# Two-layer hybrid decoder step: in an expert's down projection, the last ten row blocks move the weights past the activations

## The chip, the cores and the metric

One core of a Trainium2 chip runs the whole step as one program. The metric is the device time of one execution in microseconds (us). The kernel before was timed three times: median 1563.74 us, from 1562.69 to 1567.34 us. All data are 32-bit floats.

## What is computed

The step is a two-layer decoder for 272 prompt positions (16 meta tokens and 256 tokens) and 64 sample positions, 336 tokens in all. Each layer has a mixer (a state-space branch beside sliding-window attention) and a feed-forward part. The feed-forward part of layer 0 is one dense SwiGLU. That of layer 1 is a mixture of eight SwiGLU experts, of which each token (meta tokens left out) uses two:

```python
def swiglu(h, wg, wu, wd):
    return (jax.nn.silu(h @ wg) * (h @ wu)) @ wd
...
    logits = (hf @ w_router).astype(jnp.float32)
    top_v, top_i = lax.top_k(logits, TOP_K)
    gates = jax.nn.softmax(top_v, axis=-1)
...
    def one_block(args):
        xe, e = args
        return swiglu(xe, wg[e], wu[e], wd[e])
```

Model width is 1024, the hidden width of an expert 2816. Gate and up weights of an expert are 1024 x 2816 each, its down weights `wd` 2816 x 1024. The change concerns `@ wd` alone.

## The kernel before, in words

The program writes out the instructions of each engine by hand and orders them with semaphores. The last half of it is the expert stage. Eight experts are taken one after the other, and the rows (tokens) of an expert lie along the free dimension: `ROWS_AT` gives room for 108, 78, 112, 82, 100, 86, 90 and 96 rows, in that order (sum 752).

**Weights.** An expert's weights come as 33 slabs of 1 MB through a ring of 11 slots in SBUF: 22 slabs of gate and up, then 11 of the down weights, each with two row blocks of 128 x 1024. SyncE issues the load of a slab (L487) as soon as the slab 11 before it is free; TensorE counts `slab_free` up with the first matmul behind a slab's last one (`owed`, `pay`). TensorE waits for the arrival of each slab before its first use (`slab_here`).

**Gate and up** (`expert_pass` of TensorE, L1328). Weights are stationary, in pieces of 128 x 64, and the activations (128 x rows) move. The two 64-column halves of a 128-column piece go to the two halves of the array and of the PSUM partitions and run side by side. The 22 blocks of the hidden width are worked in six groups. ScalarE takes SiLU of the gate part (L1664), VectorE multiplies (L2195) into `hid`, whose layout is hidden width on partitions, rows along the free dimension. Groups alternate between banks 3 and 4 and banks 2 and 7.

**Down** (L1350). For each row block f from 0 to 21, eight column pieces c with two halves each: the weights 128 x 64 are stationary, `hid[:, f, :]` (128 x rows) moves, and the result is transposed (model width on partitions), in banks 5 and 6. A matmul of 32-bit floats stands as two records of matmul and two of weight load in the trace, so a row block has 32 records of each, a slab 64.

**The end of a pass.** ScalarE (L1666) and VectorE (L2203) copy banks 5 and 6 to `yT`. Meanwhile TensorE turns the gathered rows of the next expert (`turn_rows`, L1299). It then waits for `yT` and turns it back with eight transposes (L1364, one record each) into banks 2 and 7, which ScalarE (L1670) and VectorE (L2207) copy to `ytok`; GpSimd stores that (L648). After the eighth expert six matmuls (L1376) put its rows into token order.

Behind that stage a second pass for crowded experts exists in the program, under a condition that these inputs do not meet.

Of the kernel before, what the change touches and what calls it, by code (L numbers as in the profile page):

```python
# [38 lines left out]
FC = FF // 128  # L39
# [7 lines left out]
RANK_AT = (0, 7, 1, 6, 2, 5, 4, 3)  # L47
ROWS_AT = tuple(ROWS_OF_RANK[r] for r in RANK_AT)
FIRST_KEY = 4096.0
EPS = 1e-6  # L50
NEG = -1e30
PAST = 2048
# [100 lines left out]
GROUP = 4  # L153
WIDE = 4 * (FC // GROUP)
GROUPS = -(-FC // GROUP)
# [51 lines left out]
def hymba_step(nc, a, o):  # L207
# [10 lines left out]
    with scope:  # L218
# [6 lines left out]
        bank = [scope.enter_context(nc.psum_tensor(f"bank{i}", [128, 512], F32)) for i in range(8)]  # L225
# [23 lines left out]
        ident, halves, turn, cosT, sinT, iota = (C(x) for x in ("ident", "halves", "turn", "cos", "sin", "iota"))  # L249
# [93 lines left out]
        yT = arena[:, 10864:10864 + DK * SLOTS]  # L343
# [82 lines left out]
        gu_psum, silu_ready, hid_ready, down_psum = sem("gu_psum"), sem("silu_ready"), sem("hid_ready"), sem("down_psum")  # L426
# [254 lines left out]
        def _(pe):  # L681
            mm = nc.tensor.matmul
            owed = [0]

            def pay(ins):

                if owed[0]:
                    ins.then_inc(slab_free, 1)
                    owed[0] -= 1
                return ins  # L690
# [24 lines left out]
            for k in range(DK):  # L715
                if k >= 4:
                    pe.wait_ge(xT_ready, k - 3)
                for i, (t0, n) in enumerate(TILES):
                    ins = nc.tensor.transpose(bank[1 + k % 4][:, t0:t0 + n], xtok_in[0:n, i, 128 * k:128 * k + 128], ident[0:n, 0:n])
# [4 lines left out]
            for l in range(LAYERS):  # L724
# [5 lines left out]
                for k in range(DK):  # L730
                    ins = nc.tensor.transpose(bank[1][:, 24 * k:24 * k + 24], conv_rows[0:24, 128 * k:128 * k + 128], ident[0:24, 0:24])
# [17 lines left out]
                for i, (t0, n) in enumerate(TILES):  # L749
                    for k in range(DK):  # L750
                        if i == 0:
                            pe.wait_ge(hn_ready, 8 * 2 * l + k + 1)
                        ins = mm(bank[1][0:n, 136 * i:136 * i + 136], hnT[:, k, t0:t0 + n], vdt[:, k, :], start=(k == 0), stop=(k == DK - 1))  # L753
# [5 lines left out]
                for c in range(4):  # L759
                    if c >= 2:  # L760
                        pe.wait_ge(proj_dve, 7 * l + (2 if c == 2 else 3))
                    for k in range(DK):
# [3 lines left out]
                        for g in range(2):  # L766
                            ins = mm(bank[1 + (2 + c) % 4][64 * g:64 * g + 64, 0:NT], w[:, 256 * g + 64 * c:256 * g + 64 * c + 64], hnT[:, k, :], start=(k == 0), stop=(k == DK - 1))  # L767
# [360 lines left out]
                for i in range(2):  # L1128
                    pe.wait_ge(tok_ready, 5 * l + 3 + i)
                    for c in range(4):  # L1130
                        ins = nc.tensor.transpose(bank[(1, 7)[i]][:, 128 * c:128 * c + 128], ytile[i][:, 128 * c:128 * c + 128], ident)
# [142 lines left out]
            for i in range(3):  # L1274
                n = TILES[i][1]
                ins = mm(bank[3][:, 0:8], ones[0:n, :], m[0:n, i, :], start=(i == 0), stop=(i == 2))
# [28 lines left out]
            def expert_pass(k, rows, rows_next, first=False):  # L1305

                pe.wait_ge(xg_ready, 2 * k + 2)
                xg = xg_[:, 0:DK * rows].rearrange("p (k s) -> p k s", k=DK)
                hid = hid_[:, 0:FC * rows].rearrange("p (f s) -> p f s", f=FC)
                for g in range(GROUPS):  # L1310
                    nf = min(GROUP, FC - GROUP * g)
                    if g >= 2:
                        pe.wait_ge(hid_ready, k * GROUPS + (FC + g - 1))
                    elif g == 1 and not first:
                        pe.wait_ge(ytok_ready, 2 * k)
                    for w in range(2):
                        into = bank[((3, 4), (2, 7))[g % 2][w]]
                        held = [4 * g + 2 * w, 4 * g + 2 * w + 1] if nf == GROUP else [WIDE + w]
                        for j in held:
                            which, k0, nk, c0, cols = gu_slab(j)  # L1320
                            s = (MOE0 + j) % RING
                            pe.wait_ge(slab_here[s], k * (16 * FFN_SLABS // RING) + (fixed_seen[s] + 16 * (j // RING + 1)))
                            weights = slots[s].rearrange("p (k n) -> p k n", k=nk)
                            for fi in range(nf):
                                for c in range(nk):
                                    for half in range(2):
                                        part, col = slice(64 * half, 64 * half + 64), 128 * fi + 64 * half
                                        ins = mm(into[part, rows * fi:rows * fi + rows], weights[:, c, col:col + 64], xg[:, k0 + c, :],  # L1328
                                                 start=(k0 + c == 0 and fi == 0), stop=(k0 + c == DK - 1), skip_group_check=True)
                                    if fi < nf - 1 or c < nk - 1:  # L1330
                                        pay(ins)
                            owed[0] += 1
                        ins.then_inc(gu_psum, 1)
                if first:
                    pe.wait_ge(last_picked, 1)
                    for i, (t0, n) in enumerate(TILES):
                        ins = nc.tensor.transpose(bank[0][0:ROWS_AT[-1], t0:t0 + n], last_pick[0:n, i, 0:ROWS_AT[-1]], ident[0:n, 0:n])
                    ins.then_inc(last_psum, 1)
                for f in range(FC):
                    j = GU_SLABS + f // 2  # L1340
                    s = (MOE0 + j) % RING
                    if f % 2 == 0:
                        pe.wait_ge(slab_here[s], k * (16 * FFN_SLABS // RING) + (fixed_seen[s] + 16 * (j // RING + 1)))
                    if f % GROUP == 0:
                        pe.wait_ge(hid_ready, k * GROUPS + (FC + f // GROUP + 1))
                    weights = slots[s].rearrange("p (r n) -> p r n", r=2)[:, f % 2, :]
                    for c in range(DK):
                        for half in range(2):
                            part, col = slice(64 * half, 64 * half + 64), 128 * c + 64 * half
                            ins = mm(bank[5 + c // 4][part, rows * (c % 4):rows * (c % 4) + rows], weights[:, col:col + 64], hid[:, f, :],  # L1350
                                     start=(f == 0 and c % 4 == 0), stop=(f == FC - 1), skip_group_check=True)
                        if f == FC - 1 and c % 4 == 3:
                            ins.then_inc(yT_psum, 1)
                        elif c < DK - 1:
                            pay(ins)
                    owed[0] += f % 2
                if first:
                    pe.wait_ge(last_ready, 1)
                if rows_next:
                    turn_rows(k, rows_next)  # L1360
                pe.wait_ge(ytok_free, k + 1)
                pe.wait_ge(yT_ready, 2 * k + 2)
                for c in range(DK):
                    ins = nc.tensor.transpose(bank[(2, 7)[c // 4]][0:rows, 128 * (c % 4):128 * (c % 4) + 128], yT[:, rows * c:rows * c + rows], ident)  # L1364
                    if c % 4 == 3:
                        ins.then_inc(y_psum, 1)
                    else:
                        pay(ins)
                assert owed[0] == 0
# [906 lines left out]
```

## Time and profile before

| | us |
|---|---|
| median of three runs | 1563.74 |
| lowest and highest | 1562.69, 1567.34 |
| the profiled execution: its time | 1569.43 |
| the profiled execution: its span | 1567.7 |
| TensorE matmuls busy (PE), of the span | 1461.3 |
| TensorE weight loads busy (PEld) | 1212.6 |
| VectorE (DVE) busy | 282.6 |
| ScalarE (ACT) busy | 203.5 |
| GpSimd (POOL) busy | 130.3 |

The trace is of one execution. PE is the matmuls, PEld the weight loads, which overlap them. "Granted clock" is the share of TensorE's full clock (2.4 GHz) that it was given; its other level is 1.2 GHz. An idle time "<-issue" is one in which the engine waited for no semaphore that the trace shows. The queue called "instruction" brings the program's own instructions to the engines. Times of day in the views are us from the start of the span.

### The profile page before, as it was taken

What the parts mean: (1) busy time and instruction counts of PE and PEld (TensorE: products, weight loads), DVE (VectorE), ACT (ScalarE), POOL (GpSimd) and SP (SyncE); (2) the same over time, 40 slices, a digit from 0 to 9 for tenths busy, and PEclk for the clock granted to TensorE, in tenths of its full rate; (3) what the DMA queues carried; (4) which work ended last, traced back from release to release, by engine and by line L of the source; (5) the groups of instructions that cost most, each with busy time, mean ns of one, the idle gap of its engine ahead of it and who ended that gap; (6) DMA issues with size and microseconds to landing.
All of it is one profiled execution on the core that took longest, in us unless ns stands there. A gap on an engine that the chain in (4) does not pass through costs nothing.

```text
span 1567.7 us, 44059 instructions
## 1 busy us (share of the span) xinstructions
PE 1461.3 (93%) x20574; PEld 1212.6 (77%) x20574; DVE 282.6 (18%) x705; ACT 203.5 (13%) x530; POOL 130.3 (8%) x200
## 2 busy tenths in 40 slices
PE   6999999999999999999999889997899988888987
PEld 5667666666666667767998889997799978888986
DVE  2354720000000245464100000000000000000012
ACT  1245410000000024532000000000000000000000
POOL 3221116000000011111100000000000000000010
PEclk9999999999999999999999999999999999999999
DMA  9933338993323523342899999999999999999991
GB/s 249 254 114 106 110 112 286 364 320 127 123 82 119 137 85 91 95 132 94 285 396 379 360 366 349 346 340 352 349 352 361 383 352 364 334 358 346 355 375 62
DMA packets 197689, 398.49 MB, mean 254 GB/s; under 512 B 11922, under 2 KB 67866, under 8 KB 197344
## 3 DMA queue, kind: packets, MB, share of 16 engines
q1 hardware_dynamic: 180720, 346.38, 64.3%
q0 software_dynamic: 15216, 46.34, 9.3%
q8 instruction: 164, 2.69, 0.7%
q10 hardware_dynamic: 1568, 2.91, 0.7%
q14 instruction: 21, 0.17, 0.0%
HBM read 360.00 MB, written 37.57 MB: 254 GB/s over the span
## 4 chain that ended last, share of the span: by engine, by line
PE 91%; issue 5%; DVE 2%; DMA 1%; ACT 0%; SPq 0%; ACTq 0%; DVEq 0%
PE bank L1328 30%; PE bank L1350 15%; PE bank L1233 13%; PE bank L784 7%; PE bank L1250 6%; PE bank L767 2%; PE bank L1097 2%; PE bank L1080 2%; PE bank L753 1%; PE bank L1052 1%; PE bank L1064 1%; PE bank L738 1%; PE bank L707 1%; DMA arena<-in_x_sample 1%; PE bank L1364 1%
## 5 line engine op out<-in xcount | busy, mean ns | idle before, releaser
L1328 PE MATMUL bank<-arena,ring 128*64 128x108 f32 (+7 forms) x11264 | 478.2, 247 | 51.7 <-issue 51.4
L1328 PEld LDWEIGHTS bank<-arena,ring 128*64 128x64 f32 x11264 | 467.9, 138 | 62.0 <-issue 61.1
L1350 PE MATMUL bank<-arena,ring 128*64 128x108 f32 (+7 forms) x5632 | 242.4, 249 | 27.5 <-issue 27.5
L1350 PEld LDWEIGHTS bank<-arena,ring 128*64 128x64 f32 x5632 | 236.9, 140 | 32.1 <-issue 31.9
L1233 PE MATMUL bank<-hnT,ring 128*128 128x336 f32 x704 | 199.1, 446 | 1.8 <-DVE hnT L1712 1.8
L1233 PEld LDWEIGHTS bank<-hnT,ring 128*128 128x128 f32 x704 | 133.8, 190 | 67.1 <-issue 2.3
L784 PE MATMUL bank<-hnT,ring 128*128 128x336 f32 x384 | 120.1, 458 | 0.0
L2195 DVE TENSOR_TENSOR arena<-arena,bank 128x432 f32<-128x432 f32 (+15 forms) x48 | 24.6, 513 | 469.5 <-PE bank L1328 469.4
L1250 PE MATMUL bank<-arena,ring 128*128 128x336 f32 x352 | 99.6, 446 | 0.0
L784 PEld LDWEIGHTS bank<-hnT,ring 128*128 128x128 f32 x384 | 70.8, 193 | 35.0 <-issue 7.0
L1250 PEld LDWEIGHTS bank<-arena,ring 128*128 128x128 f32 x352 | 67.0, 190 | 32.5
L1664 ACT ACTIVATE arena<-bank 128x432 f32<-128x432 f32 (+15 forms) x48 | 22.0, 458 | 487.0 <-PE bank L1328 487.0
L648 POOL DMA_DIRECT2D y_rows<-arena x7 | 3.7, 534 | 677.8 <-DVE arena L2207 677.8
L2203 DVE COPY arena<-bank 128x432 f32<-128x432 f32 (+7 forms) x8 | 4.4, 550 | 252.1 <-PE bank L1350 252.1
L2069 DVE TENSOR_TENSOR arena<-arena,bank 128x336 f32<-128x336 f32 x22 | 11.1, 504 | 185.4 <-PE bank L1233 185.4
L1666 ACT ACTIVATE arena<-bank 128x432 f32<-128x432 f32 (+7 forms) x8 | 3.9, 484 | 280.3 <-PE bank L1350 280.3
L1080 PE MATMUL bank<-hnT,ring 128*128 128x336 f32 x128 | 39.3, 453 | 0.0
L1097 PE MATMUL bank<-hnT,ring 128*128 128x336 f32 x128 | 36.8, 447 | 0.0
L767 PE MATMUL bank<-hnT,ring 128*64 128x336 f32 x256 | 36.6, 447 | 0.0
L533 POOL TENSOR_TENSOR arena<-arena 128x336 f32<-128x336 f32 x15 | 13.4, 894 | 251.8 <-ACT arena L1435 251.4
L1649 ACT ACTIVATE arena<-bank 128x336 f32<-128x336 f32 x22 | 9.9, 450 | 184.6 <-PE bank L1233 184.6
L1435 ACT ACTIVATE arena<-xT 128x336 f32<-128x336 f32 x32 | 15.5, 483 | 141.9 <-DVE xT L2072 98.9
(387 smaller groups left out, 1071.2 us busy)
## 6 DMA issues: line engine op xcount, KB each, us to landing
ring<-in_moe_w_gate SPq DMA_DIRECT2D x88, 1024.0 KB, 7.6
ring<-in_moe_w_up SPq DMA_DIRECT2D x88, 1024.0 KB, 7.5
ring<-in_moe_w_down SPq DMA_DIRECT2D x88, 1024.0 KB, 6.8
ring<-in_w_in SPq DMA_DIRECT2D x16, 1024.0 KB, 6.8
ring<-in_w_gate SPq DMA_DIRECT2D x11, 1024.0 KB, 10.4
ring<-in_w_up SPq DMA_DIRECT2D x11, 1024.0 KB, 15.8
xg_rows<-arena POOLq DMA_DIRECT2D x1, 11200.0 KB, 48.5
y_rows<-arena POOLq DMA_DIRECT2D x1, 11200.0 KB, 89.4
```

What stands on the lines that cost most here:

```text
L707: i = mm(bank[0][:, 0:NT], ones[:, :], squares[n][:, k, :], start=(k == 0), stop=(k == DK - 1))
L738: ins = mm(out, w[:, k, c0:c0 + 128], hnT[:, k, :], start=(k == 0), stop=(k == DK - 1))
L767: ins = mm(bank[1 + (2 + c) % 4][64 * g:64 * g + 64, 0:NT], w[:, 256 * g + 64 * c:256 * g + 64 * c + 64], hnT[:, k, :], start=(k == 0), st ...
L784: ins = mm(bank[1 + j % 2][:, 0:NT], sl(4 + j // 2)[:, k, 128 * (j % 2):128 * (j % 2) + 128], hnT[:, k, :], start=(k == 0), stop=(k == DK ...
L1080: ins = mm(bank[where][:, 0:NT], w[:, k, 128 * (i % 4):128 * (i % 4) + 128], mixT[:, 4 + k, :], start=(k == 0), stop=(k == 3))
L1097: ins = mm(bank[where][:, 0:NT], w[:, k, 128 * (i % 4):128 * (i % 4) + 128], mixT[:, k, :], start=(k == 0), stop=(k == 3))
L1233: ins = mm(bank[1 + 2 * w + f % 2][:, 0:NT], s[:, k, 128 * (f % 2):128 * (f % 2) + 128], hnT[:, k, :], start=(k == 0), stop=(k == DK - 1))
L1250: ins = mm(bank[(5, 6, 7, 1)[i]][:, 0:NT], s[:, 128 * i:128 * i + 128], hidT[:, f, :], start=(f == 0), stop=(f == FC - 1))
L1328: ins = mm(into[part, rows * fi:rows * fi + rows], weights[:, c, col:col + 64], xg[:, k0 + c, :], start=(k0 + c == 0 and fi == 0), stop=(k ...
L1350: ins = mm(bank[5 + c // 4][part, rows * (c % 4):rows * (c % 4) + rows], weights[:, col:col + 64], hid[:, f, :], start=(f == 0 and c % 4 = ...
L1664: f(gsil[g % 2][:, 0:nf * rows], bank[(3, 2)[g % 2]][:, 0:nf * rows], ACT.Silu).then_inc(silu_ready, 1)
L2195: v.tensor_tensor(hid_[:, GROUP * rows * g:GROUP * rows * g + nf * rows], gsil[g % 2][:, 0:nf * rows], bank[(4, 7)[g % 2]][:, 0:nf * rows] ...
```

## The change

The weights of row blocks 0 to 11 are used as before. For row blocks 12 to 21 the roles are exchanged: `hid[:, f, :]` (128 x rows) is stationary, and the weights move, 512 columns at a time, so that the result comes with rows on partitions, straight into banks 2 and 7. One wait, for all groups of `hid`, stands ahead of block 12. Banks 5 and 6 are complete after block 11 and are copied to `yT` then. The eight transposes of `yT` become matmuls against the identity that add into banks 2 and 7.

```diff
+STILL = 12
...
-                    if f % GROUP == 0:
+                    if f % GROUP == 0 and f < STILL:
                         pe.wait_ge(hid_ready, k * GROUPS + (FC + f // GROUP + 1))
                     weights = slots[s].rearrange("p (r n) -> p r n", r=2)[:, f % 2, :]
+                    if f >= STILL:
+                        if f == STILL:
+                            pe.wait_ge(hid_ready, k * GROUPS + (FC + GROUPS))
+                        for half in range(2):
+                            ins = mm(bank[(2, 7)[half]][0:rows, :], hid[:, f, :], weights[:, 512 * half:512 * half + 512], start=(f == STILL), stop=False, skip_group_check=True)
+                            if half == 0:
+                                pay(ins)
+                        owed[0] += f % 2
+                        continue
                     for c in range(DK):
                         for half in range(2):
                             part, col = slice(64 * half, 64 * half + 64), 128 * c + 64 * half
                             ins = mm(bank[5 + c // 4][part, rows * (c % 4):rows * (c % 4) + rows], weights[:, col:col + 64], hid[:, f, :],
-                                     start=(f == 0 and c % 4 == 0), stop=(f == FC - 1), skip_group_check=True)
-                        if f == FC - 1 and c % 4 == 3:
+                                     start=(f == 0 and c % 4 == 0), stop=(f == STILL - 1), skip_group_check=True)
+                        if f == STILL - 1 and c % 4 == 3:
                             ins.then_inc(yT_psum, 1)
...
                 for c in range(DK):
-                    ins = nc.tensor.transpose(bank[(2, 7)[c // 4]][0:rows, 128 * (c % 4):128 * (c % 4) + 128], yT[:, rows * c:rows * c + rows], ident)
+                    ins = mm(bank[(2, 7)[c // 4]][0:rows, 128 * (c % 4):128 * (c % 4) + 128], yT[:, rows * c:rows * c + rows], ident, start=False, stop=(c % 4 == 3), skip_group_check=True)
                     if c % 4 == 3:
                         ins.then_inc(y_psum, 1)
```

## Rows read from the trace of the kernel before

**Rows 1.** The page: the chain that ended last, and the two costliest matmul groups.

```profile
PE 91%; issue 5%; DVE 2%; DMA 1%; ACT 0%; SPq 0%; ACTq 0%; DVEq 0%
...
L1328 PE MATMUL bank<-arena,ring 128*64 128x108 f32 (+7 forms) x11264 | 478.2, 247 | 51.7 <-issue 51.4
...
L1350 PE MATMUL bank<-arena,ring 128*64 128x108 f32 (+7 forms) x5632 | 242.4, 249 | 27.5 <-issue 27.5
```

**Rows 2.** Windows, one per expert: stretch, length, busy time of each engine, clock, DMA.

```profile
core 0: us, PE busy (x) PEld busy (x) DVE busy (x) ACT busy (x) POOL busy (x), PEclk, DMA share, GB/s
...
848.47:946.76 98.29, 81.05 (x2130) 78.62 (x2129) 4.51 (x9) 4.03 (x10) 0.60 (x1) 0.95 1.02 365
946.76:1051.90 105.14, 104.03 (x2129) 102.87 (x2129) 5.30 (x9) 4.65 (x10) 0.55 (x1) 1.00 1.00 345
...
sum 811.44, PE 732.02 PEld 715.40 DVE 49.34 ACT 33.75 POOL 15.18; mean PE 91.50 PEld 89.43 DVE 6.17 ACT 4.22 POOL 1.90
```

**Rows 3.** Timeline of TensorE, three experts: start, length, records, idle before.

```profile
856.49 4.57 PE L1328 MATMUL bank<-arena,ring 128*64 128x78 f32 x128 [1.49 <-issue]
862.18 4.57 PE L1328 MATMUL bank<-arena,ring 128*64 128x78 f32 x128 [1.12 <-issue]
867.55 4.57 PE L1328 MATMUL bank<-arena,ring 128*64 128x78 f32 x127 [0.81 <-issue]
872.97 4.58 PE L1328 MATMUL bank<-arena,ring 128*64 128x78 f32 x128 [0.85 <-issue]
881.36 11.49 PE L1328 MATMUL bank<-arena,ring 128*64 128x78 f32 x256 [3.81 <-issue]
...
1016.15 33.95 PE L1350 MATMUL bank<-arena,ring 128*64 128x112 f32 x703
...
1531.17 23.73 PE L1350 MATMUL bank<-arena,ring 128*64 128x96 f32 x529 [2.14 <-issue]
```

**Rows 4.** DMA view of the expert stage, 745 to 1557 us: the instruction queue.

```profile
q8 instruction: 134, 2.20, 1.1%
```

**Rows 5.** SyncE's queue, its longest waits: us in total, times, longest.

```profile
SPq L487 <- PE bank L1328: 431.5, 164, 16.8
SPq L487 <- PE bank L1350: 188.8, 78, 6.1
```

**Rows 6.** Windows on row blocks 12 to 21 of the down projection, one per expert.

```profile
1034.42:1049.89 15.47, 15.47 (x327) 15.47 (x322) 0.00 (x0) 0.52 (x1) 0.00 (x0) 1.00 1.01 345
...
1334.70:1352.00 17.30, 14.12 (x328) 13.77 (x323) 0.00 (x0) 0.39 (x1) 0.00 (x0) 0.90 0.94 318
...
1541.37:1554.71 13.34, 13.34 (x327) 13.34 (x323) 0.00 (x0) 0.44 (x1) 0.00 (x0) 1.00 0.02 4
sum 119.45, PE 108.93 PEld 106.81 DVE 0.00 ACT 3.48 POOL 0.00; mean PE 13.62 PEld 13.35 DVE 0.00 ACT 0.43 POOL 0.00
```

**Rows 7.** Groups by line, TensorE's matmuls: records, busy us, mean ns, idle before.

```profile
L1233 PE MATMUL bank<-hnT,ring 128*128 128x336 f32 x704 | 199.1, 446 | 1.8 <-DVE hnT L1712 1.8
...
L1364 PE MATMUL bank<-const,arena 128*108 128x128 f32 (+7 forms) x64 | 8.4, 274 | 1.0 <-DVE arena L2203 0.7
```

**Rows 8.** Timeline of all engines at the end, 1554 to 1568 us.

```profile
1554.93 0.56 DVE L2203 COPY arena<-bank 128x384 f32<-128x384 f32 x1 [21.15 <-PE bank L1350]
...
1555.64 1.05 PE L1364 MATMUL bank<-const,arena 128*96 128x128 f32 x8 [0.74 <-DVE arena L2203]
...
1557.47 5.42 PE L1376 MATMUL bank<-arena 96*128 96x512 f32 x12 [0.78 <-DVE arena L2207]
```

**Rows 9.** Timeline of TensorE ahead of the stage: 24 matmuls, moving 108 columns.

```profile
738.19 6.38 PE L1288 MATMUL bank<-arena 128*128 128x108 f32 x48
```

**Rows 10.** Windows from 1531 to 1557 us, when the last weights are in.

```profile
1531.00:1536.00 5.00, 4.83 (x76) 4.83 (x78) 2.71 (x3) 0.00 (x0) 0.00 (x0) 0.66 0.09 34
1536.00:1557.00 21.00, 19.95 (x467) 19.53 (x461) 0.83 (x2) 1.08 (x2) 0.00 (x0) 1.00 0.01 3
```

**Rows 11.** DMA view of 1536 to 1557 us.

```profile
q8 instruction: 4, 0.07, 1.3%
```

## The prediction

> **What bounds the kernel now.** I read the page first. The chain that ended last is 91% matmuls, and its next largest part is 5% "issue", time in which TensorE waited for no semaphore; almost all of that stands before the matmuls of gate and up (51.4 us) and of down (27.5 us) [rows 1]. So TensorE sets the time, and something that is no semaphore holds it up for about 79 us. The windows by expert say where: the eight passes take 811.4 us with 732.0 us of matmuls, and the 78-row expert idles 17.2 us of its 98.3 where the 112-row expert idles 1.1 of 105.1 [rows 2].
>
> The timeline shows the form of the gaps. In the 78-row expert TensorE runs 128 matmul records, 4.57 us, stands still for 0.8 to 3.8 us, and runs 128 again; the down projection of the 112-row expert runs 703 records, 34 us, without a gap [rows 3]. With its weight load each record is two instructions, so a gap comes every 256 instructions. The instruction queue moved 134 packets and 2.20 MB in this stage, 16.4 KB each [rows 4], and the stage has 8 x 2130 records of matmul [rows 2] and as many loads, 34,080 instructions: 254 for each packet. I take the gaps to be waits for the program's own instructions: a packet of 256 is asked for when the one before it begins and needs 5.4 to 5.7 us (the starts of the runs in rows 3), sometimes 8. 256 instructions of 78 rows are done in 4.57 us, so TensorE waits; 256 of 112 rows take 33.95 / 703 x 128 = 6.2 us, and the packet is there. That is why experts of so different sizes take nearly the same time.
>
> The other reading is that weights come late: 128 records are also two slabs. Against it stands SyncE's queue, which spent 431.5 + 188.8 us of the stage waiting for TensorE to free a slab [rows 5]: the ring is full, and the loads follow TensorE.
>
> **The change part by part.** The sum is made against the profiled execution, 1569.43 us with a span of 1567.7; the median of the runs shown is 5.7 us less, and I add the same difference to it.
>
> *The ten row blocks.* Their stretch takes 119.45 us over the eight experts now, gaps included: 108.9 of matmuls, 10.5 of gaps; 15.5 for 112 rows, 17.3 for 86 rows with its gaps and a lower clock, and 13.3 for 96 rows when the last weights are in [rows 6]. All of it goes. In its place each block has two matmuls of 512 columns, four records. A moving column costs the same whatever stands in the array: in the dense layer 199.1 us / 704 records of 336 columns are 0.283 us [rows 7], which for 512 columns makes 0.431 us. The last matmuls of the kernel move 512 columns and take 5.42 us / 12 = 0.452 us, the run-out of the last included [rows 8]. So 8 x 10 x 4 = 320 records cost 137.9 us at the first price and 144.6 at the second; I take the first, since the run is long. That is **+18.5 us** (up to +25.2). The reason is plain from the sizes: before, eight pieces of 112 to 78 moving columns pass in a block (752 on the mean over the experts, two halves beside each other), now 1024. Eighty instructions do not outrun a packet that needs 6 us, so I expect no gap inside; one may stand at its beginning, at most 3 us over the stage. The weight load of 128 x rows lies under a matmul of 0.43 us, as it does now in L1376.
>
> *The end of a pass.* A transpose is one record, eight take 1.05 us [rows 8]: with 0.274 us for one record [rows 7] that is (1.05 - 0.274) / 7 = 0.111 us from start to start. As matmuls they are two records each: 24 matmuls of L1288 stand as 48 records, 6.38 us or 0.133 each [rows 9]. Sixteen make 15 x 0.111 + 0.274 = 1.94 us, +0.9 a pass and **+7.1 us** in all; at 0.133 it would be +9. Nothing covers this: TensorE goes straight from there to the next gate and up.
>
> *What becomes earlier.* The copies to `yT` now run beside the stretch. That frees time in one place, the last pass, where no rows of a next expert are turned meanwhile: 0.74 us of waiting for VectorE goes [rows 8], **-0.7 us**. In the other seven the turning covered the copy, so nothing is won. What is late next there is the instruction packet.
>
> *The new wait* asks for all groups of `hid` at block 12. It costs nothing: blocks 0 to 11 lie between, at least 12 x 32 records, over 13 us by the 78-row rate in rows 3, and VectorE's multiplication is done in under 2. Without that cover it would be those 2 us a pass, with the ten blocks queued behind it. The slabs of the stretch come free every 3.4 us instead of 2.7 to 3.5; SyncE waits longer, but by rows 5 it has time, and no load becomes the late one. No other queue is moved.
>
> *Fewer instructions elsewhere.* A pass loses 560 instructions of the blocks and gains 16 at its end, 2.1 packets of 16.6. The gaps that go with them inside the stretch are already in the 119.45. What is left is that the long stretch lets the packet behind it arrive in time. A gap is 79.4 / 134 = 0.6 us on the mean; about half a packet in each of eight passes gains, with run-outs and clock some **-3 us**, between 0 and -8.
>
> The clock is a further gain or loss: after a gap of 2.14 us [rows 3] the granted clock was 0.66 over the next 5 us, partly at the 1.2 GHz level [rows 10]. Such stretches depend on which gaps come out long; I give that 5 us either way.
>
> Sum: 18.5 + 7.1 - 0.7 - 3 = **+21.9 us**, from +13 to +35 with the bounds: 1563.74 + 21.9 = 1585.6 us (1591.3 beside the profiled execution).
>
> *A rule beside the rows.* The rows put a gap of about 0.6 us at each packet of 256 instructions. The Trainium skill, "Runtime: NRT & Kernel Launch", section "Instruction fetch mechanics", says that instructions are refilled in blocks of 16 KiB, 256 instructions, and that the cost of crossing one is "mostly hidden". The trace agrees on the block and not on the hiding. By that rule the gaps would have another cause and stay, and the sum would be the second rival's below.
>
> **The rivals.** *1. Weights are the bound* (no change). All passes take about 100 us whatever their rows, with a DMA share near 1 [rows 2]. If the weights set that, the longer matmuls fill time in which TensorE waits anyway, and the ring makes up for the passes without idle time. Only the last pass pays, when the weights are in [rows 10]: 17.2 - 13.3 + 0.9 - 0.7 = +4.1, 1568 us. Against it: rows 5, and the 34 us without a gap in rows 3.
>
> *2. The gaps stay* (slower still). If they are not tied to the instructions, the stretch becomes 137.9 + 10.5, +28.9; with the end of the pass +35.3, 1599 us. Against it: 254 instructions for each packet.
>
> *3. Instructions run ahead* (faster). If the fetch goes on during the 17 us stretch and keeps several packets in store, the next expert begins with that many without a gap. Seven passes have such a stretch before them; with seven packets in store each would save 7 x 0.6 us, 29 us in all, and the time would be 1563.74 + 21.9 - 29 = 1556 us. It decides from 21.9 / 7 / 0.6 = 5.2 packets on. For it speaks only that TensorE is slow there. Against it: from 1536 to 1557 us, with the DMA queues empty, four packets came in 21 us [rows 11], one for each 256 instructions done (467 records [rows 10] are 934), and none ahead. The same section of that page gives TensorE's instruction memory as 2048 instructions, which would hold seven packets beside the one in use.
>
> **How the numbers follow.** The forecast, 1585.6, has 0.70; weights as the bound 0.11; the gaps stay 0.10; running ahead 0.09. About 0.3%, 4.7 us, can be told from no change here, so the first rival counts as "same", the third as "faster", the others as "slower": 0.09, 0.11, 0.80. The forecast's own range is 1576 to 1598. For 8 in 10 I add the second rival above, and on the lower side part of the first: 1566 to 1600.
>
> **What would show it.** Right: the ten blocks stand as 320 records of about 0.431 us, 17.2 us a pass whatever the rows, without gaps; eight matmuls at the end of a pass take about 1.9 us; about 17 fewer instruction packets; the gaps in gate and up stay every 128 records and of the same size; the 112-row expert, without gaps to lose, grows by some 2.7 us, as does the rest on the mean. Wrong: passes that keep their length although the blocks grew (weights); gaps inside the stretch; first gaps of a pass coming only after several packets; a 512-column record well off 0.431 us; or gaps in gate and up that become shorter, because the packet of instructions is served faster.

## The result, and the profile after

The kernel after takes 1579.84 us at the median of seven runs (1575.39 to 1582.03), the kernel before 1567.34 us in seven runs beside it: ratio 1.0079, 95% interval [1.0058, 1.0099], or +12.4 us, 9.1 to 15.5. It is slower, as forecast, by little more than half of the +21.9 us of the sum. The profiled execution took 1581.02 us (span 1579.3, mean clock 0.992).

The page of the kernel after; the rows answer to [rows 1]. Gate and up are L1329 now, the dense row blocks of down L1360, the ten moving ones L1352.

```profile
PE 92%; issue 4%; DVE 2%; ACT 0%; DMA 0%; SPq 0%; ACTq 0%; DVEq 0%
...
L1329 PE MATMUL bank<-arena,ring 128*64 128x108 f32 (+7 forms) x11264 | 474.4, 246 | 46.9 <-issue 46.6
...
L1360 PE MATMUL bank<-arena,ring 128*64 128x108 f32 (+7 forms) x3072 | 129.6, 245 | 17.6 <-issue 17.6
```

The idle time ahead of these lines, nearly all of it "<-issue", went from 79.2 us [rows 1] to 64.5. The groups of TensorE that the change put in, which answer to [rows 7]:

```profile
L1352 PE MATMUL bank<-ring,arena 128*108 128x512 f32 (+7 forms) x320 | 139.2, 594 | 0.0
L1374 PE MATMUL bank<-const,arena 128*108 128x128 f32 (+7 forms) x128 | 15.4, 273 | 0.0
```

320 records and no idle time before one of them; the matmuls against the identity are busy 15.4 us where the transposes were 8.4, and no longer wait for VectorE.

The timeline of TensorE after, at the ends of two passes and in the 78-row pass that follows the first, against [rows 3] (start, length, records, idle before):

```profile
830.38 17.42 PE L1352 MATMUL bank<-ring,arena 128*108 128x512 f32 x40
847.63 0.71 PE L1300 MATMUL bank<-const,arena 78*128 78x78 f32 x8
848.17 1.94 PE L1374 MATMUL bank<-const,arena 128*108 128x128 f32 x16
850.04 11.49 PE L1329 MATMUL bank<-arena,ring 128*64 128x78 f32 x330
862.80 4.57 PE L1329 MATMUL bank<-arena,ring 128*64 128x78 f32 x128 [1.26 <-issue]
869.54 4.57 PE L1329 MATMUL bank<-arena,ring 128*64 128x78 f32 x127 [2.17 <-issue]
876.05 4.57 PE L1329 MATMUL bank<-arena,ring 128*64 128x78 f32 x128 [1.95 <-issue]
882.80 6.20 PE L1329 MATMUL bank<-arena,ring 128*64 128x78 f32 x128 [2.18 <-issue]
...
955.12 67.69 PE L1329 MATMUL bank<-arena,ring 128*64 128x112 f32 x1408
1022.63 18.57 PE L1360 MATMUL bank<-arena,ring 128*64 128x112 f32 x384
1041.13 17.42 PE L1352 MATMUL bank<-ring,arena 128*112 128x512 f32 x40
```

A stretch is 40 records, and from its start to the next work are 847.63 - 830.38 = 17.25 us: 0.431 us a record, whatever the rows. The gaps of gate and up still come every 128 records, and some are longer than before. The whole pass of 112 rows has none.

The trace also has the time of every packet of the instruction queue, and this says what a gap waits for. In the stage before, 69 gaps of more than 0.2 us stand ahead of L1328 and L1350; 68 of them end 1.2 to 1.6 us after such a packet has landed (the other is the first of the stage). After, it is 55 of 56, with the same 1.2 to 1.6 us. A gap does not stand where TensorE waits for weights either: a slab has 64 records, and the first gap of the 78-row pass comes behind 185 records before and 330 after, 57 and 10 records into a slab.

The windows by expert, after, against [rows 2]:

```profile
744.95:850.04 105.09, 104.31 (x1859) 92.75 (x1859) 8.49 (x24) 4.57 (x9) 5.79 (x6) 1.00 0.96 353
850.04:955.12 105.08, 85.27 (x1858) 71.89 (x1857) 4.51 (x9) 4.03 (x9) 0.60 (x1) 0.98 1.00 341
955.12:1060.83 105.71, 105.71 (x1858) 95.31 (x1857) 5.31 (x9) 4.66 (x9) 0.55 (x1) 1.00 0.99 338
1060.83:1161.02 100.19, 87.89 (x1858) 74.75 (x1857) 4.57 (x9) 4.08 (x9) 0.52 (x1) 0.98 1.02 357
...
1260.90:1361.29 100.39, 90.75 (x1857) 77.72 (x1857) 4.64 (x9) 4.13 (x9) 0.52 (x1) 0.98 1.01 356
...
sum 823.35, PE 759.54 PEld 660.72 DVE 49.37 ACT 33.99 POOL 15.23; mean PE 94.94 PEld 82.59 DVE 6.17 ACT 4.25 POOL 1.90
```

The same passes before, which the rows ahead of the prediction left out (108, 82, 86 and 96 rows):

```profile
745.29:848.47 103.18, 101.61 (x2132) 99.76 (x2132) 8.48 (x24) 4.29 (x9) 5.78 (x6) 1.00 0.96 354
...
1051.90:1153.81 101.91, 83.38 (x2129) 81.07 (x2128) 4.57 (x9) 4.07 (x10) 0.52 (x1) 0.97 0.98 347
...
1251.65:1353.85 102.20, 85.78 (x2130) 82.85 (x2129) 4.64 (x9) 4.13 (x10) 0.52 (x1) 0.98 1.01 353
...
1456.27:1556.69 100.42, 92.25 (x2121) 90.21 (x2120) 12.06 (x14) 3.94 (x9) 6.18 (x7) 0.98 0.77 277
```

The stage grew from 811.4 to 823.4 us, +12, which is all of the difference. Matmuls are busy 27.5 us longer, so idle time gave back the rest, 15.6 us. It is spread unevenly: 78 rows +6.8 us, 108 rows +1.9, 112 rows +0.6, but 82 and 86 rows -1.7 and -1.8. Of these only the first is clearly more than the 1.9 us by which a pass of unchanged instructions differs between two executions (e6 below).

The instruction queue, from the page after; before it moved 164 packets, 2.69 MB. Seventeen are gone, as forecast.

```profile
q8 instruction: 147, 2.41, 0.6%
```

### The profile page after: what moved, and what is told of

Same layout as the page of the kernel before. It is cut to its first block, busy times and chain, and to the rows that moved or that the text cites. A ratio compares the mean times of both kernels' runs of the same rounds, so it can differ in the third digit from the quotient of the medians.

```text
span 1579.3 us, 39691 instructions
## 1 busy us (share of the span) xinstructions
PE 1489.9 (94%) x18398; PEld 1157.5 (73%) x18398; DVE 282.2 (18%) x705; ACT 203.5 (13%) x530; POOL 130.6 (8%) x200
## 3 DMA queue, kind: packets, MB, share of 16 engines
q10 hardware_dynamic: 1568, 2.91, 0.6%
## 4 chain that ended last, share of the span: by engine, by line
PE 92%; issue 4%; DVE 2%; ACT 0%; DMA 0%; SPq 0%; ACTq 0%; DVEq 0%
PE bank L1329 30%; PE bank L1234 13%; PE bank L1352 9%; PE bank L1360 8%; PE bank L785 7%; PE bank L1251 6%; PE bank L768 2%; PE bank L1098 2%; PE bank L1081 2%; PE bank L754 1%; PE bank L1374 1%; PE bank L1053 1%; PE bank L1065 1%; PE bank L739 1%; PE bank L708 1%
## 5 line engine op out<-in xcount | busy, mean ns | idle before, releaser
L1329 PE MATMUL bank<-arena,ring 128*64 128x108 f32 (+7 forms) x11264 | 474.4, 246 | 46.9 <-issue 46.6
L1329 PEld LDWEIGHTS bank<-arena,ring 128*64 128x64 f32 x11264 | 465.0, 138 | 56.1 <-issue 55.4
L1360 PE MATMUL bank<-arena,ring 128*64 128x108 f32 (+7 forms) x3072 | 129.6, 245 | 17.6 <-issue 17.6
L1360 PEld LDWEIGHTS bank<-arena,ring 128*64 128x64 f32 x3072 | 126.0, 137 | 20.4 <-issue 20.2
L1352 PE MATMUL bank<-ring,arena 128*108 128x512 f32 (+7 forms) x320 | 139.2, 594 | 0.0
L1352 PEld LDWEIGHTS bank<-ring,arena 128*108 128x108 f32 (+7 forms) x320 | 51.1, 162 | 82.2 <-issue 81.3
L785 PEld LDWEIGHTS bank<-hnT,ring 128*128 128x128 f32 x384 | 70.4, 192 | 34.8 <-issue 6.5
L1081 PE MATMUL bank<-hnT,ring 128*128 128x336 f32 x128 | 39.3, 452 | 0.0
L1445 ACT ACTIVATE arena<-xT 128x336 f32<-128x336 f32 x32 | 15.2, 483 | 140.4 <-DVE xT L2082 98.9
```

The source lines that it names most:

```text
L785: ins = mm(bank[1 + j % 2][:, 0:NT], sl(4 + j // 2)[:, k, 128 * (j % 2):128 * (j % 2) + 128], hnT[:, k, :], start=(k == 0), stop=(k == DK ...
L1081: ins = mm(bank[where][:, 0:NT], w[:, k, 128 * (i % 4):128 * (i % 4) + 128], mixT[:, 4 + k, :], start=(k == 0), stop=(k == 3))
L1352: ins = mm(bank[(2, 7)[half]][0:rows, :], hid[:, f, :], weights[:, 512 * half:512 * half + 512], start=(f == STILL), stop=False, skip_grou ...
```

## The experiments

The question was where some 10 us of the price had gone. My theory was that the gaps are waits for packets of 256 instructions which queue behind the weights, and that the change moved passes to places where these waits are shorter. The rivals: chance of the profiled run; other work that the end of a pass had covered; fewer weights in flight. Ratios are to the kernel before on the same chip.

**e1: the end of a pass alone.** The kernel before, with its transposes as matmuls:

```diff
-                    ins = nc.tensor.transpose(bank[(2, 7)[c // 4]][0:rows, 128 * (c % 4):128 * (c % 4) + 128], yT[:, rows * c:rows * c + rows], ident)
+                    ins = mm(bank[(2, 7)[c // 4]][0:rows, 128 * (c % 4):128 * (c % 4) + 128], yT[:, rows * c:rows * c + rows], ident, start=(c % 4 == 0), stop=(c % 4 == 3), skip_group_check=True)
```

> The kernel before with one part of the change alone: the eight transposes at the end of a pass are matmuls against the identity. Their price in the sum was +7.1 us: 16 records of 0.111 us and a run-out, 1.9 us a pass instead of 1.05. Theory A (TensorE goes straight on, nothing covers them): +7 us, ratio 1.0045. Theory B (the instruction packet that is on its way at the end of a pass covers part of them): +0 to +3 us, and the next gap gets shorter by as much.

Measured 1564.09 us, ratio 1.0013 [0.9991, 1.0036]: +2.0 us, at most 5.6. Its records have the full price:

```profile
L1364 PE MATMUL bank<-const,arena 128*108 128x128 f32 (+7 forms) x128 | 15.6, 275 | 0.9 <-DVE arena L2203 0.7
```

15.6 us of busy time against 8.4 [rows 7] is +7.2, and at least 1.6 us of it, by the ratio itself 5, do not arrive at the end of the kernel. So my sentence "nothing covers this" does not hold. My explanation is that while TensorE turns `yT`, the next packet of instructions is on its way, so that the time of the one is not waited for the other. This is not shown: in the profiled execution the idle time ahead of L1328 and L1350 fell only from 79.2 to 77.8 us, and the edit also moves the packets' boundaries by 16 instructions a pass, which has an effect of its own (e6 to e8).

**e2: the ten moving blocks spread over the projection** (blocks 3, 5, ... 21), so that each covers a packet:

```diff
-STILL = 12
+MOVING = tuple(range(3, FC, 2))
...
-                    if f >= STILL:
+                    if f in moving:
```

> The changed kernel with the same ten moving blocks in another order: blocks 3, 5, 7, ... 21 instead of 12 to 21. Instructions, weights and arithmetic are the same. Theory 'packets of instructions' (a packet of 256 instructions takes about 5.9 us; a moving block gives it 1.7 us for 8 instructions): a packet's 256 instructions then last about 10 us in the down projection, and the gaps that are left there, 22 us with run-outs, nearly all go: about 1561 us, 18 less than the changed kernel and some 6 less than before. Theory 'gaps have nothing to do with instructions' (weights, or time alone): as the changed kernel, about 1580 us, with gaps between the blocks every 128 records or so.

Measured 1597.23 us, 1.0216 [1.0177, 1.0255]: far slower than either theory said. The expected thing happened in the dense blocks, whose gaps shrank from 17.6 to 4.5 us, but two others came. Groups and timeline of TensorE in e2:

```profile
L1354 PE MATMUL bank<-ring,arena 128*108 128x512 f32 (+7 forms) x320 | 158.0, 616 | 7.4 <-DVE arena L2207 7.4
L1362 PE MATMUL bank<-arena,ring 128*64 128x108 f32 (+7 forms) x3072 | 142.9, 247 | 4.5 <-issue 4.5
```

```profile
1022.68 4.78 PE L1362 MATMUL bank<-arena,ring 128*64 128x112 f32 x95
1027.38 1.97 PE L1354 MATMUL bank<-ring,arena 128*112 128x512 f32 x4
1029.29 1.75 PE L1362 MATMUL bank<-arena,ring 128*64 128x112 f32 x32
1030.97 1.97 PE L1354 MATMUL bank<-ring,arena 128*112 128x512 f32 x4
1032.87 1.75 PE L1362 MATMUL bank<-arena,ring 128*64 128x112 f32 x32
1034.55 1.97 PE L1354 MATMUL bank<-ring,arena 128*112 128x512 f32 x4
...
1549.33 3.46 PE L1354 MATMUL bank<-ring,arena 128*96 128x512 f32 x4 [7.35 <-DVE arena L2207]
```

From one moving block to the next are 1034.55 - 1030.97 = 3.58 us. A moving block of 1.72 us (four records of 0.431) and 32 dense records at the pace of the gap-free pass (18.50 us from start to start for 384, so 1.54) make 3.26. An exchange between half-width and full-width weights costs about 0.16 us on the mean of the two directions. The kernel after has one a pass, e2 nineteen: 8 x 18 x 0.16 = 23 us. A further 7.4 us are the new wait for all groups of `hid`, which now stands ahead of block 3: in the last pass VectorE multiplies the last group (L2207 here) only after it has waited for gathered rows, and TensorE waits for it. Together these make 23 + 7.4 - 13.1 = 17 us over the kernel after; the two profiled executions differ by 16.6 (1597.59 and 1581.02 us). The Trainium skill, "TensorEngine Tiling (Array Packing)", section "Key Properties", says that a change of the tiling mode drains TensorE. The timeline agrees that each exchange loses time and gives its size for this kernel; that it is a drain it does not show.

**e3 and e5: an eighth of the weight bytes,** in the kernel before and in the kernel after. Only 16 of a slab's 128 partitions are loaded; all matmuls stay.

```diff
-                    sp.dma_start(dst, src).then_inc(slab_here[s], 16)
+                    sp.dma_start(dst[0:16], src[0:16]).then_inc(slab_here[s], 16)
```

> The kernel before; each load of an expert's slab brings 16 of its 128 partitions, one eighth of the bytes. Seven eighths of the expert weights are left out. Theory 'a packet of instructions waits behind weights in the DMA queues': a packet comes about 2.5 us after it is asked for, as at the end of the kernel before, no expert has gaps, each pass takes its rows' own time (72 to 101 us and 2), and the time falls by some 100 to 110 us to about 1460. Theory 'a packet takes nearly 6 us whatever else is moved': the gaps stay, about 1565 us.

> The changed kernel with loads of 16 of 128 partitions, as in the run of light weights of the kernel before (1461 us); seven eighths of the expert weights are left out. Without gaps the change shows its bare price: 137.9 us for the moving blocks against 103.7 for the same blocks without gaps (from the records' distance in the runs without gaps), +34, +7 for the end of a pass, -1 for the last copy: about 1501 us. What the change costs more here than with all weights (12 us) is what it gets back from gaps. Theory 'the stretch is as dear as the sum says': 1498 to 1503. Theory 'the moving blocks or the new end are cheaper than their records' (hidden under something): under 1490.

Measured 1461.25 us and 1496.08 us, one run each: as expected, the second just under its band. Groups and windows of e3:

```profile
L1328 PE MATMUL bank<-arena,ring 128*64 128x108 f32 (+7 forms) x11264 | 458.4, 244 | 0.7 <-issue 0.7
...
L1350 PE MATMUL bank<-arena,ring 128*64 128x108 f32 (+7 forms) x5632 | 229.1, 244 | 0.0
```

```profile
847.46:921.01 73.55, 73.55 (x2129) 73.27 (x2129) 4.51 (x9) 4.03 (x10) 0.60 (x1) 1.00 0.26 75
921.01:1024.24 103.23, 103.13 (x2130) 102.67 (x2129) 5.31 (x9) 4.66 (x10) 0.55 (x1) 1.00 0.19 54
...
sum 700.62, PE 699.63 PEld 696.29 DVE 49.32 ACT 33.79 POOL 15.19; mean PE 87.45 PEld 87.04 DVE 6.16 ACT 4.22 POOL 1.90
```

And of e5:

```profile
926.94:1032.65 105.71, 105.71 (x1857) 95.31 (x1856) 5.31 (x9) 4.66 (x9) 0.55 (x1) 1.00 0.18 52
...
sum 739.88, PE 739.88 PEld 651.68 DVE 49.53 ACT 33.97 POOL 15.23; mean PE 92.48 PEld 81.46 DVE 6.19 ACT 4.25 POOL 1.90
```

With the same instructions and as many packets (134 in the stage), the gaps are gone, and the 78-row pass takes 73.6 us instead of 98.3 [rows 2]. So a gap needs both, a packet's boundary (its spacing) and weights on the DMA queues. The packet's own transfer takes nearly as long in either kernel, 1.05 us at the median before and 1.15 in e3. What the weights lengthen is the time until it begins: behind a gap of the kernel before 3.7 us at the median from TensorE's restart, and 1.4 us behind the restart at 1531.17 [rows 3], when the last weights were all but in. By itself e3 does not speak against weights as the bound, since it makes them early too; the times of the packets above do.

The pair also gives the bare price of the change: 739.9 - 700.6 = 39.3 us of the stage. (The two totals differ by 34.8, since what lies ahead of the stage was 4.3 us shorter in e5.) And it gives the cost of the gaps, their run-outs and low clock included: 811.4 - 700.6 = 110.8 us before, 823.4 - 739.9 = 83.5 us after. **The change costs 39.3 us and gives back 27.3: 14.6 of it is idle time of TensorE, 12.7 is busy time, the run-outs and the low clock.**

**e4: few moving blocks, spread, in small passes only,** where gaps are longest:

```diff
+MOVING = {78: (4, 8, 12, 16, 20), 82: (4, 9, 14, 19), 86: (4, 9, 14, 19), 90: (5, 11, 17), 96: (7, 15)}
...
+                moving = MOVING.get(rows, ())
```

> Fewer moving blocks, spread, and in the experts with gaps alone: five of the 22 blocks for 78 rows, four for 82 and 86, three for 90, two for 96; none, and the old transposes, for 100, 108 and 112. Theory 'packets of instructions': each moving block fills the time that TensorE would wait for the packet, about 5.7, 5.4, 4.9, 4.1 and 3.1 us a pass, 23 us; the end of five passes costs 4; about -19 us, 1548 us, ratio 0.988. Theory 'gaps have nothing to do with instructions': 18 blocks longer by 0.4 to 0.6 us, +10, and +4 at the ends: about 1581 us.

Measured 1558.25 us, 0.9963 [0.9934, 0.9991]: faster than the kernel before, by less than expected. The idle time of the dense blocks fell as it should, from 27.5 to 9.0 us, and that of gate and up did not (51.7 and 53.8). Of the 13 us that are missing (0.9963 - 0.988), the exchanges of e2 (18 blocks, two each, 0.16 us) explain about 6; the rest is open.

**e6, e7, e8: the same kernels, with slabs counted free later.** A slab is 128 instructions, so in each pass the release stands at a fixed place of each packet, and a change of the instruction count moves it. The edit delays it by a number of pairs of matmuls (8 instructions each) chosen for each pass:

```diff
+LATER = {82: 4, 86: 9, 90: 4, 96: 13}
...
-                                    if fi < nf - 1 or c < nk - 1:
+                                    if (fi < nf - 1 or c < nk - 1) and nk * fi + c >= later:
                                         pay(ins)
...
-                        elif c < DK - 1:
+                        elif c < DK - 1 and DK * (f % 2) + c >= later:
```

e6 is the kernel before with the table shown; e7 the kernel after with {78: 4, 82: 13, 86: 5, 90: 9, 96: 14, 100: 1}, its places put where those of before stood; e8 is e4 with {82: 5, 86: 4, 90: 9, 96: 6, 100: 10}.

> The kernel before; in four of the eight experts a slab is counted as free some matmuls later within the next slab (4 pairs for 82 and 90 rows, 9 for 86, 13 for 96, a pair being 8 instructions). Same instructions, work and order. In the traces a packet took about 5.8 us in passes whose slabs begin 0 to 25 instructions behind a packet's boundary, and 6.0 to 6.15 us where they begin 60 to 110 behind; the shift brings the four passes to 3 to 14. Theory 'position' (the packet waits behind the slab loads issued at a fixed place of the instruction stream): 0.2 to 0.3 us for each of some 16 packets in the passes of 82, 86 and 90 rows, about -12 us (1551, ratio 0.992), gaps in these passes shorter. Theory 'chance' (the differences between passes come from elsewhere): no change within 4 us.

> The changed kernel with slabs released later, so that in the six passes of 78, 82, 86, 90, 96 and 100 rows they stand to the packets' boundaries where they stood in the kernel before (4, 13, 5, 9, 14 and 1 pairs later). Theory 'position': part of what the change gets back in gate and up is a better position in the passes of 82, 86 and 90 rows, and a worse one for 78; with the old positions the gate and up parts lose about 72 us to gaps, as before, instead of 64, and the kernel is 6 to 10 us slower than the changed one, ratio to the kernel before about 1.013. Theory 'chance', or 'the stretch itself makes the later gaps shorter': no change, ratio 1.008.

> The kernel with few, spread moving blocks in the experts with gaps (1558 against 1563 us), with slabs released later in the passes of 82, 86, 90, 96 and 100 rows (5, 4, 9, 6, 10 pairs), so that they begin 7 to 14 instructions behind a packet's boundary. Theory 'position': 0.2 to 0.3 us for each packet of gate and up, some 11 in each of four or five passes, about -12 us more: 1546, ratio 0.989. Theory 'chance': as without the shift, 0.996.

e6: 1550.62 us, 0.992 [0.9891, 0.995], as "position" expected: 12.5 us from nothing but a later release. e8: 1545.03 us, 0.9889 [0.9862, 0.9916], as expected too, and faster than both kernels. e7: 1572.56 us, 1.0063 [1.0038, 1.0088], not as "position" expected: it should have lost what the kernel after had won by its places, and came out no slower; the 1.008 of the other theories lies in its interval. So the time of a release matters, but "worse places" were not worse there. Groups and windows of e6:

```profile
L1330 PE MATMUL bank<-arena,ring 128*64 128x108 f32 (+7 forms) x11264 | 473.0, 245 | 48.2 <-issue 47.9
...
L1352 PE MATMUL bank<-arena,ring 128*64 128x108 f32 (+7 forms) x5632 | 238.7, 246 | 24.4 <-issue 24.2
```

```profile
747.40:849.58 102.18, 101.51 (x2131) 99.75 (x2131) 7.56 (x23) 4.29 (x9) 5.78 (x6) 1.00 0.96 355
849.58:949.20 99.62, 81.52 (x2129) 79.25 (x2128) 4.52 (x9) 4.03 (x10) 0.60 (x1) 0.95 1.02 364
949.20:1052.43 103.23, 103.13 (x2129) 102.67 (x2129) 5.30 (x9) 4.65 (x10) 0.55 (x1) 1.00 1.01 350
...
sum 796.23, PE 723.38 PEld 707.74 DVE 48.44 ACT 33.74 POOL 15.18; mean PE 90.42 PEld 88.47 DVE 6.05 ACT 4.22 POOL 1.90
```

The four passes that were shifted (82, 86, 90 and 96 rows) became 4.9, 5.0, 1.9 and 2.7 us shorter than before, 14.5 of the 15.2 us that the stage lost. The first three passes, shown here, are instruction for instruction those of the kernel before, and still differ from it by -1.0, +1.3 and -1.9 us: that much lies between two executions.

**e9, e10, e11: place, or merely later?** e9 keeps every place and lets one slab less be outstanding:

```diff
-                    sp.wait_ge(slab_free, k * FFN_SLABS + (MOE0 + j - RING + 1))
+                    sp.wait_ge(slab_free, k * FFN_SLABS + (MOE0 + j - RING + 2))
```

e10 is e6 with LATER = {78: 11, 86: 5, 96: 10}, e11 the kernel after with {78: 4, 90: 12, 96: 11}.

> The kernel before, in which SyncE waits for one slab more to be read before it issues the next, so that one slab of weights less is outstanding throughout; the slab is still counted free at the same instruction of each slab, so the release stands where it stood to the 256-instruction packets. Theory A (what counts is at which instruction of a packet the slabs are released): no change, ratio 0.998 to 1.002, about 1564 us. Theory B (fewer weights in flight let each packet through sooner): faster, about as much as the kernel before with later release in four passes, ratio 0.990 to 0.996. If TensorE then waits for weights at the start of a pass: slower, over 1.002.

> The kernel before, with the slabs of three passes (78, 86 and 96 rows) counted free 11, 5 and 10 pairs of matmuls later, which puts the release of all five passes under 100 rows some 100 to 107 instructions behind a packet's boundary, where those of 82 and 90 rows already have it. Theory A (position): these places are the costly ones, so slower than before by 4 to 6 us, ratio 1.0025 to 1.004. Theory B (any later release helps, since fewer weights are outstanding): faster, ratio 0.993 to 0.997.

> The kernel after, with the slabs of the passes of 78, 90 and 96 rows counted free 4, 12 and 11 pairs of matmuls later, so that all releases stand 1 to 25 instructions behind a packet's boundary, as in the kernel before with later release in four passes (ratio 0.992 there). Theory A (position): at equally good places the change costs 15 to 22 us over that kernel: ratio to the kernel before 1.002 to 1.006, about 1570 us. If the change itself shortens the gaps and position has no part in it: as the kernel after, 1.008.

e9: 1560.93 us, 0.9977 [0.9955, 0.9998], between the two bands and nearer the first: one slab less helps by some 3.6 us (0.3 to 7.0), not by the 12.5 of e6. e10: 1564.8 us, 1.0014 [0.9989, 1.0038]: a later release in three passes does not help, as it must if lateness alone counted; that it harms is not resolved. Its pass of 96 rows, moved to a "bad" place, became shorter in the one execution that was traced, 96.9 us against 100.4 before, which stays unexplained:

```profile
1452.83:1549.69 96.86, 89.99 (x2121) 88.36 (x2120) 12.07 (x14) 3.94 (x9) 6.18 (x7) 1.00 0.79 288
```

e11: 1568.15 us, 1.0031 [1.0011, 1.0051], as "position" expected: 7.5 us less than the kernel after, and its idle time (groups of e11) is 52.8 us against 64.5:

```profile
L1331 PE MATMUL bank<-arena,ring 128*64 128x108 f32 (+7 forms) x11264 | 473.1, 246 | 39.0 <-issue 38.5 <-DVE arena L2207 0.3
...
L1362 PE MATMUL bank<-arena,ring 128*64 128x108 f32 (+7 forms) x3072 | 129.6, 245 | 13.8 <-issue 13.7
```

Between e6 and e11, which have their releases at equally early places, the change costs 1.0031 - 0.992 = 0.011 or 17.4 us, with the two intervals 12 to 23.

**The ten traces together.** The places can be sorted once more, after the fact, over the five passes under 100 rows in the ten traced kernels that have all weights and the whole ring (all but e3, e5 and e9). In 21 of these 50 passes a slab is counted free at most 20 instructions behind a packet's boundary. Their packets in gate and up lie 5.93 us apart on the mean (5.50 to 6.39), those of the other 29 passes 6.25 us (5.96 to 6.54), and among the 29 a later place is hardly worse than one just past 20. The kernel before has one such early pass of the five (78 rows), e10 none, e6 five; the kernel after has one (82 rows), e7 one, e11 four; e4 has one, e8 five. Each early pass more is worth 2.5 to 3.1 us by the ratios of e6, e8 and e11, and e7, which won one and lost one, stayed as it was.

## Why the prediction was right, and where its size was off

**What bounds the kernel: right.** The gaps are waits for packets of instructions. All but the first of the stage end 1.2 to 1.6 us after a packet has landed. They vanish with the weight traffic (e3, e5), keep the spacing of 128 records, and 17 packets went with the instructions that were left out.

**The ten blocks, +18.5: right.** 8 x 17.25 = 138.0 us in place of 119.45 [rows 6], no gap inside. Without gaps on either side the stretch would have cost 39.3 - 7.0 (end of pass) + 0.7 (the wait for `yT`) = 33 us more; 14.5 us of gaps and low clock went with the old blocks, which the window of [rows 6] had in it.

**The end of a pass, +7.1: right by records, mis-sized in effect.** Busy time rose by 15.4 - 8.4 = 7.0 us; by itself (e1) the edit costs +2.0 us, at most 5.6. So "nothing covers this" did not hold, and part of the -12.8 below may lie here.

**The wait for `yT`, -0.7: right.** No idle time stands before L1374 now. **The new wait, 0: right,** with no idle time before L1352, but not for the whole reason given. "Done in under 2" holds for seven passes (0.4 to 0.5 us after gate and up). In the last pass VectorE first waits for gathered rows, and its multiplication ended 12.7 us after gate and up, 6.6 us ahead of block 12. That the cover was long enough there was luck; ahead of block 3 (e2) it was not.

**Fewer gaps elsewhere, -3 (0 to -8): the step that failed by size.** The stage grew by 12.0 us in the profiled pair, the terms above make 18.5 + 7.0 - 0.7 = 24.8, so this term was -12.8. I took the mean gap of 0.6 us for half a packet a pass, "with run-outs and clock". The groups show what it was made of. Outside the ten blocks the idle time fell from 79.2 - 10.5 = 68.7 us [rows 1, rows 6] to 64.5, by 4.2, which is inside the bounds. The busy time of the same matmuls fell by 7.7: gate and up from 478.2 to 474.4, blocks 0 to 11 from 242.4 - 108.9 = 133.5 to 129.6. So it was less the gaps than what hangs on them, the run-outs and the clock, that was priced too low. The clock, to which I gave 5 us either way, is a part of it: 30.7 us of the stage ran at the 1.2 GHz level before, 10.2 after. The other 0.9 us are not placed.

How far this holds in an ordinary execution stays **open**. The profiled execution of the kernel before had a mean clock of 0.986; in 61 others beside e1 to e11 it was 0.986 to 0.994, 0.991 on the mean, and 0.991 as well over the seven runs of the kernel after. The seven runs of each kernel still give +12.4, so the whole is not chance of one execution, but its division between idle time, run-outs and clock was traced in one pair alone.

Three causes were left out of the sum or priced too low. First, the end of a pass costs less than its records (e1, about 5 us by the ratio, at least 1.6). Second, the packet behind the stretch is early. The 78-row pass began like this before, and runs 330 records to its first gap now:

```profile
848.47 6.53 PE L1328 MATMUL bank<-arena,ring 128*64 128x78 f32 x185
```

In the passes of 78, 82, 86, 90 and 96 rows the first gap now stands at the third, third, third, third and fourth boundary of a packet, before at the second, third, first, fourth and fourth: two boundaries less with a gap, in balance. Third, the change shifts the releases against the packets. A later release alone moved the time by -12.5 us (e6), -7.5 (e11 against the kernel after) and -11.6 (e8 against e4), while one slab less in flight is worth 3.6 us (e9) and a later release as such nothing (e10). But between the kernels before and after this about cancels, with one early pass each: it was lost by 78 rows (packets 5.88 us apart before, 6.42 after) and won by 82 rows (6.17 and 5.90). That fits how these two passes moved against each other, and does not make the 12.8 us.

The 112-row pass needs 103.23 us without gaps (e3) and took 105.14 before [rows 2], and 105.71 both after and without gaps (e5). Its own price is 2.5 us, where I said 2.7; it grew by 0.6, since 1.9 us of gaps went. Whether the change took these is not shown: e6, the same instructions up to there, has 103.23 us too.

**The signs and the range.** Two of the signs of being right did not come: the gaps of gate and up did not keep their size (51.7 and 46.9 us), and the 112-row pass did not grow by 2.7. The bounds named in the parts, all taken one way, reach from +11.9 to +41.5, so +13 to +35 was a choice inside them, and +12.4 lies just below it. That 1579.84 us lies inside 1576 to 1598 is partly luck: the sum stood on 1563.74 us for the kernel before, which took 1567.34 in the seven runs.

**The rivals.** Weights as the bound: the gaps end with a packet's landing and stand inside slabs, one slab less in flight made the kernel no slower (e9), and the total rose by more than the 4 us of that case. The gaps stay: their idle time fell by 14.7 us, 79.2 to 64.5. Instructions run ahead: behind the stretch TensorE ran 330 records, 2.6 packets, before the first gap, far from the 5.2 from which it decides; of the seven packets that would have to be in store, nothing is seen.

## What to carry to other kernels

Where TensorE is in front and yet idles at even distances of instructions, count instructions: half-width matmuls of few columns spend a packet in less time than it takes to arrive through busy DMA queues, and fewer, longer matmuls can then cost less than their records say (here 12 us instead of 39.3). Price such a change twice, with the gaps and without (a copy with light weights gives the second), and ask of each added piece whether a packet is on its way meanwhile. Before work is restructured, try to ask for the next slab a few matmuls later, so that the release comes just behind a packet's boundary: that alone was worth 0.8% here, with a few moving blocks besides 1.1%.

## What was not expected of the hardware

- Packets of instructions come late while weights fill the DMA queues: gaps, run-outs and low clock cost 110.8 us of an 811 us stage, and with an eighth of the bytes 0.7 us of gaps are left. The Trainium skill, "Runtime: NRT & Kernel Launch", section "Instruction fetch mechanics", calls the crossing of a block "mostly hidden"; e3 agrees with it and the kernel before does not.
- An exchange between half-width and full-width weights cost about 0.16 us, the mean of both directions (e2).
- A release 4 to 13 pairs of matmuls later in four of eight passes made the kernel 12.5 us faster (e6). Over ten traces packets lie 5.93 us apart where a slab is counted free at most 20 instructions behind a packet's boundary, and 6.25 elsewhere.
